# Decoder block with a convolution branch: the activated rows' way back, the loads of the adaLN weights and the order of the LayerNorm work in the mixing pass

## What was changed

- Tiles 1 to 7: `unmix` waits for all eight Silu chunks and issues four transfers of 128 KB with one semaphore, in place of eight transfers of 64 KB in two groups of four.
- Tile 0: no transfers. PE multiplies `zp` by columns of the identity into four PSUM banks (`unmix_phases`, 16 products of 256 columns), and ACT copies the banks into `zT`. The next tile's rows are loaded once the second gate chunk is projected.
- `load_quad` waits for the transposes of the next tile and is issued behind the squares, not after the LayerNorm's last product. `mod_quad` writes another bank and runs before the third pooling projection, and DVE takes its result behind the row statistics of the next tile.
- DVE computes the variance after the residual sum of one row block; the second sum, and all four row statistics, come later.
- From tile 1 on POOL's squares 2 and 3 go to the pooling window buffers, so that they don't wait for DVE's sums.

```diff
--- before.py
+++ after.py
@@ -171,6 +171,11 @@
     o_yg = [o_xs + NXS * 4096] + [o_h1 + 2048 + 2048 * i for i in range(3)]
     yg = [at("yg%d" % i, o_yg[i], [P, T])[:, :] for i in range(NY)]
 
+    def squared(it, c):
+        if c < 2 or it == 0:
+            return nrm[2 if c == 0 else 3]
+        return win2[c - 2][:, 0:T]
+
     identf = at("identf", o_s, [P, NTAB])
     zeros = at("zeros", o_w, [P, 8, PAD], BF16)
     g1b = at("g1b", o_ln1, [P, D])
@@ -196,7 +201,7 @@
     q_x2 = [sig("q_x2_%d" % i, 16) for i in range(2)]
     q_zero = sig("q_zero", 16)
     q_glu = [sig("q_glu%d" % c, 16) for c in range(4)]
-    q_z = [sig("q_z%d" % u, 64) for u in range(2)]
+    q_z = sig("q_z", 64)
     q_tap = [sig("q_tap%d" % c, 64) for c in range(4)]
     q_x1 = [sig("q_x1_%d" % s, 16) for s in range(NSUB)]
     q_h2 = [sig("q_h2_%d" % i, 16) for i in range(2)]
@@ -210,11 +215,12 @@
     t_mod, t_rg = sig("t_mod", 1), sig("t_rg", 1)
     t_tr = sig("t_tr", 4)
     t_a1, t_p, t_conv, t_stat = sig("t_a1", 8), sig("t_p", 4), sig("t_conv", 4), sig("t_stat", 1)
-    t_g, t_pw, t_o = sig("t_g", 16), sig("t_pw", 16), sig("t_o", 8)
+    t_perm, t_g, t_pw, t_o = sig("t_perm", 4), sig("t_g", 16), sig("t_pw", 16), sig("t_o", 8)
     t_u, t_d = sig("t_u", 44), sig("t_d", 8)
 
     a_set = sig("a_set", 2)
     a_sig, a_ub, a_conv, a_ms, a_z = sig("a_sig", 4), sig("a_ub", 4), sig("a_conv", 8), sig("a_ms", 3), sig("a_z", 8)
+    a_zt = sig("a_zt", 4)
     a_gate, a_xn, a_xn2 = sig("a_gate", 16), sig("a_xn", 4), sig("a_xn2", 4)
     a_ln1, a_ln2, a_ln0, a_lnf = sig("a_ln1", 2), sig("a_ln2", 2), sig("a_ln0", 4), sig("a_lnf", 8)
     a_ht, a_hat = sig("a_ht", 8), sig("a_hat", 4)
@@ -242,8 +248,8 @@
     def k_res(it):
         return 2 * it + 4 if it < last else 2 * last + 3
 
-    def q_z_all(it, u):
-        return q_z[u].sem, 64 * (it + 1)
+    def q_z_all(it):
+        return q_z.sem, 64 * it
 
     def slot_here(s, k):
         return q_xr[s].sem, 16 * (k + 1)
@@ -267,7 +273,7 @@
     conv_bank = A + B
     banks_tr = C + E
     bank_mean, bank_sq = C
-    bank_mod = E[0]
+    bank_mod = C[0]
 
     def pair_o(it, s):
         return (out_pair if it < last else out_pair_last)[s]
@@ -328,12 +334,11 @@
 
         def unmix(it):
 
-            for u in range(2):
-                e.wait_ge(*a_z.at(it, 4 * u + 3))
-                for h in range(2):
-                    for w in range(2):
-                        e.dma_start(out=zT[64 * h:64 * h + 64, 2 * u:2 * u + 2, w * HB:(w + 1) * HB],
-                                    in_=zp[w::2, 4 * u + h:4 * u + 4:2, :]).then_inc(q_z[u].sem, 16)
+            e.wait_ge(*a_z.at(it, 7))
+            for h in range(2):
+                for w in range(2):
+                    e.dma_start(out=zT[64 * h:64 * h + 64, :, w * HB:(w + 1) * HB],
+                                in_=zp[w::2, h:8:2, :]).then_inc(q_z.sem, 16)
 
         def store_x1(it, s):
             r0 = it * T + s * P
@@ -367,7 +372,7 @@
                 if it == 1 and c > 0:
                     load_out_weight(3 + c)
             if it == 0:
-                unmix(0)
+                e.wait_ge(*t_g.at(0, 3))
                 for s in range(NSUB):
                     load_front(1, s)
 
@@ -618,6 +623,20 @@
             free[bank_mean] = v_z.at(it, 3)
             free[bank_sq] = v_var.at(it, 0)
 
+        def unmix_phases(it):
+
+            for c in range(4):
+                b = (E + A)[c]
+                e.wait_ge(*free[b])
+                for w in range(2):
+                    for h in range(2):
+                        mm = e.matmul(ps[64 * h:64 * h + 64, b, w * HB:(w + 1) * HB], lhsT=identb[:, w::2],
+                                      rhs=zp[:, 2 * c + h, :], start=True, stop=True, tile_position=(0, 64 * h))
+                        if w == 0:
+                            mm._wait_ge(*a_z.at(it, 2 * c + h))
+                mm.then_inc(t_perm.sem, 1)
+                free[b] = a_zt.at(it, c)
+
         def gate(it, j):
             pair = gate_pair[j]
             for w in range(2):
@@ -633,8 +652,10 @@
             for c in range(4):
                 mm = e.matmul(ps[:, bc, :], lhsT=wpw[:, c, j * P:(j + 1) * P], rhs=zT[:, c, :],
                               start=(c == 0), stop=(c == 3))
-                if j == 0 and c % 2 == 0:
-                    mm._wait_ge(*q_z_all(it, c // 2))
+                if j == 0 and it == 0:
+                    mm._wait_ge(*a_zt.at(0, c))
+                elif j == 0 and c == 0:
+                    mm._wait_ge(*q_z_all(it))
             mm.then_inc(t_pw.sem, 1)
             free[bc] = v_gate.at(it, 2 * j)
             e.wait_ge(*free[bd])
@@ -682,11 +703,11 @@
                 free[pair[1]] = a_sig.at(it, c)
                 if it == 1 and c == 1:
                     mod_rows(2, ada_a, C)
-                if it > 1 and c == 1:
-                    mod_quad(it - 2)
             for g in range(4):
                 if it == 0:
                     e.wait_ge(q_win[4 + g // 2].sem, 16)
+                if it > 1 and g == 2:
+                    mod_quad(it - 2)
                 proj(it, 8 + g, pool_bank[g]).then_inc(t_p.sem, 1)
                 free[pool_bank[g]] = a_ub.at(it, g)
             if it > 0:
@@ -710,6 +731,7 @@
             gate(it, 2)
             if it == 0:
                 idle_products(12, E[0])
+                unmix_phases(0)
                 e.wait_ge(q_wpw.sem, 16)
                 e.wait_ge(q_wpool.sem, 16)
             if it > 0:
@@ -932,6 +954,10 @@
                 e.activation(out=zp[:, k, :], in_=yb[:, k, :], func=AF.Silu,
                              scale=cols[:, C_LNAG + k:C_LNAG + k + 1], bias=cols[:, C_LNAB + k:C_LNAB + k + 1])._wait_ge(
                     *v_z.at(it, 4 + k // 2)).then_inc(a_z.sem, 1)
+            if it == 0:
+                for c in range(4):
+                    e.activation(out=zT[:, c, :], in_=ps[:, (E + A)[c], :], func=AF.Copy)._wait_ge(
+                        *t_perm.at(it, c)).then_inc(a_zt.sem, 1)
             gates(it, 2)
             if it > 0:
                 rstd(a_ln1, it - 1, 0, lnt[:, 1, :], mv1[:, :, 1], rs1[:, :], v_ln1.at(it - 1, 11))
@@ -1110,7 +1136,7 @@
                 e.tensor_tensor(out=nrm[0], in0=nrm[0], in1=here, op=ALU.add)._wait_ge(
                     *v_sum.at(it, 2 * c - 4)).then_inc(v_sum.sem, 1)
                 e.wait_ge(*p_sq.at(it, c))
-                e.tensor_tensor(out=nrm[2], in0=nrm[2], in1=nrm[3], op=ALU.add)._wait_ge(
+                e.tensor_tensor(out=nrm[2], in0=nrm[2], in1=squared(it, c), op=ALU.add)._wait_ge(
                     *v_sum.at(it, 2 * c - 3)).then_inc(v_sum.sem, 1)
 
         def presum_halves(it):
@@ -1158,8 +1184,6 @@
                     e.tensor_tensor(out=g1b[:, hs], in0=ps[:, C[h], :], in1=g1b[:, hs], op=ALU.add)._wait_ge(
                         q_brow.sem, 16).then_inc(v_row.sem, 1)
                 e.wait_ge(*v_row.at(0, 1))
-            if it > 1:
-                mod_quad_out(it - 2)
             gate_glu(it, 2)
             if 1 < it < last:
                 front_stats(ahead, 0)
@@ -1172,6 +1196,8 @@
                 front_stats(ahead, 1)
             if 0 < it < last:
                 front_stats(ahead, 2)
+            if it > 1:
+                mod_quad_out(it - 2)
             if it == 1:
                 fold(2)
             pool_out(it, 0)
@@ -1206,9 +1232,7 @@
                     presum(it, c)
                 presum_halves(it)
             if it > 0:
-                for s in range(2):
-                    mix_res(it - 1, s)
-                    mix_norm(it - 1, s)
+                mix_res(it - 1, 0)
             e.wait_ge(*a_ms.at(it, 0))
             e.tensor_tensor(out=nrm[0][:, 0:HB], in0=ps[:, bank_sq, 0:HB], in1=nrm[0][:, 0:HB], op=ALU.subtract)._wait_ge(
                 *t_stat.at(it, 0)).then_inc(v_var.sem, 1)
@@ -1218,6 +1242,8 @@
                                 op=ALU.subtract).then_inc(v_z.sem, 1)
             if it == 0:
                 pool_out(it, 2)
+            else:
+                mix_res(it - 1, 1)
             e.wait_ge(*a_ms.at(it, 2))
             for c in range(4):
                 both = yb[:, 2 * c:2 * c + 2, :]
@@ -1226,8 +1252,8 @@
             if it > 0:
                 mix_res(it - 1, 2)
                 mix_res(it - 1, 3)
-                mix_norm(it - 1, 2)
-                mix_norm(it - 1, 3)
+                for s in range(NSUB):
+                    mix_norm(it - 1, s)
             for j in range(KC):
                 gate_products(it, j)
                 if it == 0 and j == 0:
@@ -1348,9 +1374,9 @@
                 if c == 0:
                     for k in range(4):
                         e.wait_ge(q_glu[k].sem, 16 * (it + 1))
-                elif c > 1:
+                elif c > 1 and it == 0:
                     e.wait_ge(*v_sum.at(it, 2 * c - 3))
-                e.tensor_tensor(out=nrm[2 if c == 0 else 3], in0=here, in1=here, op=ALU.mult)._wait_ge(
```

(11 more changed lines are left out.)

## The computation

```python
def layer_norm(x, g=None, b=None):            # over the channels, eps 1e-5
    ...
mod = silu(c) @ w_ada + b_ada                 # w_ada: 1024 x 6144
sh1, sc1, g1, sh2, sc2, g2 = split(mod, 6)

h = layer_norm(x) * (1 + sc1) + sh1
a_val, a_gate, u_pool, gate_a, gate_b = split(h @ w_in, [512, 1024, 1536, 2560])
ya = a_val * sigmoid(a_gate)
ya = causal_dwconv(ya, w_dw_a, b_dw_a)        # 31 taps, 512 channels
ya = silu(layer_norm(ya, ln_a_g, ln_a_b)) @ w_pw_a
pooled = causal_multiscale_pool(u_pool)       # windows 2, 4, 8, 16
yb = einsum(pooled, w_pool) * pool_scale
merged = sigmoid(gate_a) * ya + sigmoid(gate_b) * yb
x = layer_norm(ALPHA * x + g1 * (merged @ w_out), ln1_g, ln1_b)

h = layer_norm(x) * (1 + sc2) + sh2
up = causal_dwconv(h @ w_up, w_dw_f, b_dw_f)  # 3 taps, 5632 channels
v, gt = split(up, 2)
x = layer_norm(ALPHA * x + g2 * ((gelu(gt) * v) @ w_down), ln2_g, ln2_b)
```

## Where the time went without the edit

| | before |
|---|---|
| median of 3 runs | 1767.03 us |
| lowest, highest | 1758.25, 1832.23 us |
| profiled execution, its own time | 1754.78 us |
| span of its slowest core | 1752.3 us |
| PE busy | 1591.2 us (91%) |
| DVE busy | 1230.1 us (70%) |
| ACT busy | 847.1 us (48%) |
| POOL busy | 580.5 us (33%) |
| chain that ended last | PE 60%, DVE 15%, DMA 10%, ACT 7%, POOL 4% |

### Profiler output for the unedited kernel

The page is one execution under the profiler, slowest core; times in us unless marked ns, Lnnn a source line. Parts: engine busy times, 40 slices in busy tenths (PEclk is TensorE's granted clock), DMA queues, the critical chain, the costliest instruction groups (busy, mean ns, idle before and its releaser), DMA issues.

```text
span 1752.0 us, 24746 instructions; the slowest of 8 cores (1733.0 to 1752.3 us)
## 1 busy us (share of the span) xinstructions
PE 1591.2 (91%) x8570; PEld 737.4 (42%) x8570; DVE 1230.1 (70%) x1775; ACT 847.1 (48%) x1619; POOL 580.5 (33%) x776
## 2 busy tenths in 40 slices
PE   2838889898989898969999999999999999999998
PEld 1414434343434343424344444444444444444443
DVE  2134676767676767558786969869699697796986
ACT  2226535354444445342663845627537365374460
POOL 1231434242424242423450522404315134052240
PEclk9969999998999999989999999999999999999999
DMA  9993646574748384787872211222222222221101
GB/s 174 162 187 100 167 128 164 109 184 96 195 85 206 72 210 82 185 173 180 179 205 86 91 49 67 84 70 76 67 85 85 61 79 78 85 85 49 73 1 60
DMA packets 132986, 200.21 MB, mean 114 GB/s; under 512 B 41136, under 2 KB 90544, under 8 KB 130992
## 3 DMA queue, kind: packets, MB, share of 16 engines
q1 hardware_dynamic: 116368, 155.91, 30.8%
q0 software_dynamic: 7792, 38.54, 13.7%
q10 hardware_dynamic: 8704, 4.20, 0.9%
HBM read 180.47 MB, written 56.14 MB: 135 GB/s over the span
## 4 chain that ended last, share of the span: by engine, by line
PE 60%; DVE 15%; DMA 10%; ACT 7%; POOL 4%; issue 3%; SPq 2%; ACTq 0%; DVEq 0%; POOLq 0%
PE ps L747 30%; PE ps L761 15%; PE ps L590 11%; DMA sb_zT<-sb_zp 5%; PE ps L634 3%; POOL sb_sq L1353 2%; DVE sb_st L1013 2%; DVE sb_xr L1038 2%; DMA sb_ada_b<-wada 2%; ACT sb_xb L811 2%; DVE sb_xr L1048 1%; DVE sb_yb L1217 1%; DMA sb_xr<-x 1%; SPq L335 1%; DVE sb_xr L1036 1%
## 5 line engine op out<-in xcount | busy, mean ns | idle before, releaser
L747 PE MATMUL ps<-sb_hT,sb_wup 128*128 128x512 bf16 x2816 | 612.6, 380 | 3.5 <-DVE sb_xr L1048 3.4
L747 PEld LDWEIGHTS ps<-sb_hT,sb_wup 128*128 128x128 bf16 x2816 | 276.1, 98 | 338.5 <-DVE sb_xr L1048 3.9
L590 PE MATMUL ps<-sb_hT,sb_win 128*128 128x512 bf16 x1792 | 402.5, 382 | 12.2 <-DVE sb_modcols L1073 10.6
L761 PE MATMUL ps<-sb_wdn,sb_gT 128*128 128x512 bf16 x1408 | 305.2, 379 | 1.3 <-POOL sb_gT L1445 1.3
L590 PEld LDWEIGHTS ps<-sb_hT,sb_win 128*128 128x128 bf16 x1792 | 175.3, 99 | 230.5 <-DVE sb_modcols L1073 13.5
L1445 POOL TENSOR_TENSOR sb_gT<-sb_yg,sb_sc 128x512 bf16<-128x512 f32 x176 | 224.3, 1276 | 52.2 <-ACT sb_yg L963 51.1
L761 PEld LDWEIGHTS ps<-sb_wdn,sb_gT 128*128 128x128 bf16 x1408 | 137.6, 98 | 167.8 <-DVE sb_sc L1257 1.7
L1434 POOL TENSOR_TENSOR sb_mg<-sb_sc 128x512 bf16<-128x512 f32 x64 | 108.1, 1690 | 232.8 <-DVE sb_sc L1090 232.8
L977 ACT ACTIVATE sb_yg<-ps,sb_cols 128x512 f32<-128x512 f32 x176 | 137.8, 783 | 65.6 <-PE ps L747 65.5
L977 ACT ACTIVATE sb_sc<-ps,sb_cols 128x512 f32<-128x512 f32 x176 | 136.1, 774 | 42.9 <-PE ps L747 31.3
L634 PE MATMUL ps<-sb_zT,sb_wpw 128*128 128x512 bf16 x256 | 78.8, 436 | 78.3 <-DMA sb_zT<-sb_zp 76.4
(11 more groups left out here) (117 smaller groups left out, 1524.0 us busy)
## 6 DMA issues: line engine op xcount, KB each, us to landing
sb_xr<-x SPq DMA_DIRECT2D x64, 512.0 KB, 5.1
sb_xs<-x SPq DMA_DIRECT2D x60, 512.0 KB, 4.2
sb_taps<-glu SPq DMA_DIRECT2D x128, 134.0 KB, 5.1
x<-sb_xr SPq DMA_DIRECT2D x32, 512.0 KB, 3.3
out<-sb_xs SPq DMA_DIRECT2D x31, 512.0 KB, 2.6
wsc<-wff POOLq DMA_DIRECT2D x21, 512.0 KB, 6.3
sb_win<-win POOLq DMA_DIRECT2D x14, 512.0 KB, 33.1
sb_wup<-wsc SPq DMA_DIRECT2D x14, 512.0 KB, 17.3
```

The source lines that it names most:

```text
L590: mm = e.matmul(ps[:, b, :], lhsT=win[:, k, kc, :], rhs=hT[it % 2][:, kc, :], start=(kc == 0), stop=(kc == KC - 1))
L747: mm = e.matmul(ps[:, b, :], lhsT=wup[n][:, w, kc, :], rhs=hT[0][:, kc, :], start=(kc == 0), stop=(kc == KC - 1))
L761: mm = e.matmul(ps[:, b, :], lhsT=gT[:, n, s * P:(s + 1) * P], rhs=wdn[:, n, h * 512:(h + 1) * 512], start=(n == 0), stop=(n == NFF - 1))
```

## Forecast, written ahead of the run

PE was taken as the busy engine, stopped longest by the wait for activated rows. Seven tiles' 42 us plus tile 0's 12 us gave 54 us off about 1763 us, so 1709, stated as 1712 us, range 1690 to 1737.

## On the chip

| | before | after |
|---|---|---|
| median | 1766.87 us (4 runs) | 1690.32 us (4 runs) |
| lowest, highest | 1758.25, 1832.23 us | 1681.46, 1695.02 us |
| span of the slowest core in the profile | 1752.3 us | 1687.3 us |
| PE busy | 1591.2 us | 1591.0 us |
| tile period, mean of 8 cores | 90.1 us | 82.0 us |

A forecast was written before the change was run, and what follows sets the result against it.

The forecast's parts named there:

- lead of the quarter: Middle tiles: the w_ada quarter's load gets about 12 us of lead on the transfers, helping them land by 500 to 502.
- earlier variance: Middle tile: one residual sum stays ahead, so the variance chain starts 4.2 us earlier; the second sum gives back about 1 us.
- A middle tile: Shorter row wait, faster restart and half the modulation stop together save 6 us a tile, 42 us in seven tiles.
- wait for the rows: Before a middle tile's first branch product: 3.5 to 5 us of PE's 7.0 us wait for activated rows go.
- slow restart: After the row wait, PE, whose three products took 1.48 us, restarts a little faster; no separate size given.
- Four issues in place of eight: Middle-tile transfers start on all chunks, near 494, as four issues, helping them land by 500 to 502.
- The modulation stop: Six 1.8 us PE stops for DVE's modulation column: up to 1.8 us a tile goes, half of it counted.
- Tile 0: Identity products and four PSUM copies put the first branch product near 110, not 123.70; 12 us counted as weights are loading.
- Tile 7: Counted among the seven tiles that each save 6 us, 42 us together.
- The strongest way to miss: DVE's work from branch products to next gating is the real cycle and four late transfers land no sooner: 1769 us.

## Review

### Why the prediction was right, and where its sizes were off

The forecast was 1712 us, within 1690 to 1737, with faster by over 2% as the likely case. Measured were 1690.32 us, ratio 0.958 (0.953 to 0.963). The direction was right. The size was not: 54 us were forecast against about 74 us measured, and the time lies only 0.3 us inside the fast end of the range, so that it fell inside at all is luck.

**The main cause.** In the tiles 1 to 6 PE waited 6.6 us (mean of tiles and cores) in front of the first branch product until the activated rows had come back, and most of that wait came from another load. A quarter of a w_ada part (1 MB as it lands) was issued 0.2 us after the first of the transfers that bring these rows, and took 9.4 us to land. Its queue took 65% of the 16 DMA engines' time in these 9.4 us, and the queue of the transfers 20%. With the change whole, but this load at its old place, the transfers took 8.4 us to land in the median and not 3.6, the tile period was 87.8 us and not 82.0, and the kernel took 36 us more. The kernel before with nothing changed but this load was 31 us faster (ratio 0.982), and its transfers landed in 2.1 us and not 7.7. The Trainium skill, "DMA: Bandwidth & Descriptors", section "Queues, rings and completion order", says that each DMA engine takes turns between the queues for which it has work. These runs agree with it in that the transfers of the middle tiles were slow only beside the other queue's load; they do not show the turns themselves. The forecast named this lead of the quarter as one help of three and gave it no size of its own.

**The parts.** Each undone alone in the changed kernel cost: the early load of the quarter 36 us, the identity products of tile 0 19 us, the earlier variance 18 us, the later products of the quarter 3 us (not told apart from none), four transfers in place of eight minus 3 us (not told apart either). That is 73 us together. That it comes so near to the 74 us of the whole is in part chance: each is known to about 10 us, and they are not independent, as the quarter's load gave 31 us as the first of the parts and 36 us as the last. POOL's squares in the pooling window buffers were not undone alone.

**A middle tile: 6 us forecast, 8.1 us measured** (period 90.1 to 82.0 us, mean of the cores). The forecast let 3.5 to 5 us of the wait for the rows go; 5.4 us went in the mean (5.9 us between the two tiles of the slowest cores). The term that was most mis-sized is the slow restart, taken as "a little faster", with about 1 us left for it in the 6 us; PE's busy time fell by 2.0 us a tile. After 7.0 us of idling PE ran at a granted clock of 0.50, its 1.2 GHz level, and ten products took 3.8 us; after 1.1 us of idling the clock was 1.00 and they took 2.2 us. The kernels between the two fit in: with a mean wait of 2.3 us (the variance put back) or 2.7 us (only the quarter's load moved), PE was busy 79.7 and 79.8 us a tile, between the 78.7 us of the whole change and the 80.7 us before. A wait that gets short enough gives back the slow stretch behind it too. Two smaller terms: DVE's sums in front of the statistics products cost PE 0.9 us a tile before and nothing after, which was not in the forecast, and the wait for the taps grew by 1.7 us a tile.

**The earlier variance** was read rightly. The gap between the start of ACT's square and the variance went from 4.64 to 0.49 us, and the first Silu chunk came 5.1 us after the square's start and not 8.0 us: 2.9 us sooner, where about 3 us were forecast.

**Four issues in place of eight** was a step that failed. It was counted as a help, and it was none: with eight transfers in the changed kernel the tiles 2 to 6 had no wait at all for the rows, the period was 80.9 us, and the time was 1678.5 us (ratio 0.956, 0.953 to 0.959), no slower than with four. The first four of eight small ones start on the first half of the rows, and in these tiles they landed in 2.1 us each in the median; four large ones wait for all rows and took 3.5 us each. Beside the quarter's load the small ones had taken 6.6 us.

**The modulation stop**, in which PE waits 1.8 us in six tiles until DVE has taken the result of the quarter's products, 10.6 us in all, was counted at half its length because the taps of the convolution hang on DVE's pace. Even half was too much. With the products at their old place the stops were back and the kernel took only 3 us more, which is not told apart from none; the wait for the taps fell from 23.3 to 9.6 us at the same time.

**Tile 0: 12 us forecast, 19 us measured** by putting the transfers back there. The first branch product was to come near 110 us, 13.7 us sooner, of which 12 us were counted because weights load at that time. It came at 106.83 in place of 123.70, 16.9 us sooner, and the tiles behind kept this lead. With the transfers, now four, put back at that place, PE waited 18.1 us for them.

**Tile 7** was counted like the middle tiles, and gained less: from the last branch start in tile 6 to the one with all rows in tile 7 it was 99.3 us before (686.20 to 785.47) and is 96.4 us. Its transfers still run beside the loads of the second pass's weights, and PE waits 12.4 us there. No run moved those loads.

**The strongest way to miss**, that DVE's work between the branch products and the next gating is the real cycle, did not come true: moving one load alone brought the period to 85.5 us. But this chain is what PE meets next. In the changed kernel the chain that ended last goes this way from tile 6 into tile 7 (start us, us, what):

```profile
653.50 0.70 DVE sb_glu L1106
654.27 7.02 DMA glu<-sb_glu
...
669.90 7.28 DMA sb_taps<-glu
677.32 1.64 PE ps L608 x32
```

The first gated chunk leaves DVE at 654.2, its store lands 7 us later, SyncE issues 16 tap transfers, and the last lands at 677.2. In a middle tile PE waits 1.9 us in the mean for these taps.

### What to carry to other kernels

When a small transfer on the critical path takes several times its best landing time, look first for what else is in flight in those microseconds, and move that, before its size or the number of issues is touched. Count a wait of PE with the slow stretch behind it: if it gets short enough for the clock to stay up, both go. And a short stop ahead of a wait that something else sets can be worth much less than its length: here 10.6 us of stops gave 3 us, not told apart from none.

### What the runs showed of the hardware that was not expected

- A transfer between two SBUF tiles of 64 KB in rows of 512 bytes landed in 2.1 us in the middle tiles once the 1 MB load by POOL's queue had been moved away, in 6.6 us in the median beside that load, and in up to 17.8 us beside the weights. One of 128 KB took 3.0 to 3.7 us in the middle tiles, 8.3 us in the median beside that load, and up to 16.7 us beside the weights.
- Sixteen identity products of 256 columns and four PSUM copies were done in about 3 us, mostly under the last Silu chunks. With transfers in their place, under the load of the weights, PE waited 18.1 us.
- A wait for taps of 2.2 us was enough, in some tiles, for PE to run the transposes behind it slowly. On core 5 of the changed kernel, behind waits of 0.49 and 2.23 us, the 32 transposes from 594.85 took 3.54 us, at a granted clock of 0.53, where it is 1.96 us at full clock. In other tiles a wait of that length had no such end: on core 4 one of 2.25 us at 512.21 was followed by transposes of 1.96 us.
